# Two-part chunks split at tile 2, stores of the convolution by SyncE, x bias and centring on GpSimd, and the first four mixer products at once

### What is the reference?

```python
def conformer_conv(h, w1, b1, w_dw, b_dw, ln_g, ln_b, w2, b2):
    u = h @ w1 + b1                                  # "pw1": 1024 -> 2048
    a, g = jnp.split(u, 2, axis=-1)
    u = a * jax.nn.sigmoid(g)                        # "glu"
    u = lax.conv_general_dilated(u, w_dw[:, None, :], window_strides=(1,),
        padding=[(CONV_WIDTH - 1, 0)], ...) + b_dw   # "conv", width 31, by channel
    u = jax.nn.silu(layer_norm(u, ln_g, ln_b))       # "st", "rt", "ln"
    return u @ w2 + b2                               # "pw2"

for i in range(DEPTH):
    h = modulate(rms_norm(x, norm_mix_g[i]), sh_m, sc_m)
    y = conformer_conv(h, ...)   # multiscale_pool(h, ...) in layer 1
    x = x + (1.0 + g_m) * y
    h = modulate(rms_norm(x, norm_ffn_g[i]), sh_f, sc_f)
    x = x + (1.0 + g_f) * ((silu(h @ w_gate) * (h @ w_up)) @ w_down)
return rms_norm(x, final_g)
```

### What was edited?

1. The two-part chunks are cut after tile 1 (block 110) rather than after tile 2 (block 158), with buffers of their own for both parts, and the first parts are done earlier in the list.
2. The statistics of tile 0 and the layer norms of tiles 0 and 1 stand ahead of the last two half chunks or among them; the products of tiles 0 and 1 with w2 are put around the second parts in a new function `ramp()`. The products of tiles 2 to 4 follow inside the FFN's work, as before.
3. The first four w2 products of tiles 0 and 1 run at once, chunk by chunk, in four PSUM banks.
4. GpSimd takes the x bias (40 operations, from ScalarE), the centring of all tiles but half of tile 0 (from VectorE) and the squares of three tile passes (from ScalarE). VectorE takes the last 8 convolution evictions.
5. Four temporaries rather than two serve the layer norms of tiles 0 to 1 and the FFN norm of tile 0. The w1 and w2 loads are cut into more pieces.

```diff
-SPLIT = TB0[3]
+SPLIT = TB0[2]
...
+POOL_SQ3 = [("a3", 2), ("a3", 4), ("f0", 1)]
...
-    base += [(oc, j) for js in (TILES[:3], TILES[3:]) for oc in (6, 7) for j in js]
+    base += [(oc, j) for js in (TILES[:2], TILES[2:]) for oc in (6, 7) for j in js]
...
-    for c, at in enumerate(((1, 2), (3, 4), (5, 6), (8, 9), (10, 11), (13, 14), (16, 16), (18, 18))):
+    for c, at in enumerate(((1, 2), (3, 4), (5, 6), (7, 8), (9, 10), (11, 12), (14, 15), (15, 16))):
...
-        after[8 + i // 4].append(t)
+        after[2 + i // 3].append(t)
+    for c in range(NCH):
+        for j in range(2):
+            after[14 + c // 2 if c < 6 else 11 + c].append(("sq", "a3", j, c))
+    after[18] += [("st", "a3", 0), ("mean", 0), ("vr", 0), ("rt", "a3", 0)]
...
-        if i >= 17:
-            out += sq("a3", 0)[2 * (i - 17):2 * (i - 16)]
-    out += [("conv", 6, g, 1) for g in range(NG)] + sq("a3", 0)[6:7] + sq("a3", 1)[:6] + sq("a3", 0)[7:] + lnorm(0)[:2]
-    out += [("mods", 10)]
-    return out + sq("a3", 1)[6:] + [("conv", 7, g, 1) for g in range(NG)]
-
+    return out
+
+
+def ramp():
+
+    ln0, ln1 = ([("ln", j, c) for c in range(NCH)] for j in range(2))
+    out = [("st", "a3", 1), ("mean", 1), ("wt", 0, 0)] + ln0[:1] + [("vr", 1)] + ln0[1:] + [("rt", "a3", 1)]
+    pw2 = with_squares([("pw2", 0, do) for do in range(NCH)], "f0", 0)
+    out += pw2[:8] + [("conv", 6, g, 1) for g in range(NG)] + ln1[:1] + pw2[8:10] + ln1[1:3] + pw2[10:12] + ln1[3:5] + pw2[12:] + ln1[5:]
+    out += [("conv", c, g, 1) for c in (7,) for g in range(NG)] + [("mods", 10), ("ada", 11), ("st", "f0", 0), ("rt", "f0", 0)]
+    pw2 = with_squares([("pw2", 1, do) for do in range(NCH)], "f0", 1)
+    sc = norm("f0", 0)[3:]
+    return out + sc[:5] + pw2[:7] + sc[5:] + pw2[7:]
...
+        def by_pool(k, j, c):
+
+            return k in POOL_SQ or (k, j) in POOL_SQ3
+
+        def by_pool_cen(s):
+
+            return s[1] >= 1 or s[2] % 2 == 1
+
+        def by_dve(s):
+
+            return s[1] == NCH - 1 and s[3] == 1
...
+        def tb_of(s):
+
+            i = TBS_I[s]
+            return (TB + SG)[i % 4] if i < RAMP_TB else TB[i % 2]
...
-                for c in range(1, NCH):
+                for c in range(1, 5):
                     up_load(c)
                     v_store(c - 1)
+                up_load(5)
+                v_store(4)
+                up_load(6)
+                v_store(5)
+                up_load(7)
+                v_store(6)
                 up_load(6, 1)
                 v_store(7)
                 up_load(7, 1)
...
+                def x_bias(s):
...
+                    e.tensor_scalar(xv("f0", j, c), xv("f0", j, c), DER[:, 0, 2, c:c + 1], None, ALU.add).then_inc(pool_xb.sem, 1)
...
+                    if j < 2 and do == 0:
+                        for o in range(4):
+                            bank_free(("pw2", j, o))
+                        for kc in range(NCH):
+                            if j == 0 and kc in (0, 4, 6):
+                                e.wait_ge(d_w2[{0: 0, 4: 2, 6: 1}[kc]], 16)
                             e.wait_ge(act_tb.sem, act_tb.at["ln", j, kc])
...
+                            for o in range(4):
+                                m = e.matmul(cols(bank_of(("pw2", j, o)), n), W2[:, kc, o * 128:(o + 1) * 128], uv("f0", j, kc),
+                                             start=kc == 0, stop=kc == NCH - 1)
```

More of the change, by code:

```diff
@@ L155 @@
     "f1": [(0.01, 0.21, 0.69), (0, 0.25, 0.71), (0.02, 0.18, 0.56), (0.29, 0.34, 0.92), (0.2, 0.5, 0.63)],
-    "stats": [(0, 0), (0.89, 0.89)],
-    "late": [0.96],
+    "late": [0.3],
 }
@@ L225, in order @@
 def order():
-    out = first_order()
-    out += [("rc", "a3", 0), ("w2", 1), ("ada", 11), ("wt", 0, 0)]
+    out = first_order() + ramp()
     before = None
-    first = [("ln", 0, c) for c in range(NCH)]
-    for k in range(NTL + 3):
+    for k in range(3, NTL + 3):
         tracks = []
-        if 2 <= k < NTL + 2:
+        if k < NTL + 2:
             at, lo, hi = PLACE["f0"][k - 2]
             tracks += [(norm("f0", k - 2)[:2], at, at), (norm("f0", k - 2)[2:], lo, hi)]
[L236 to L243, removed]
-            tracks.append(([("mods", 11), ("ada", 12), ("der", 0, "gf")], PLACE["late"][0], PLACE["late"][0]))
+        if k == 3:
+            tracks.append(([("wt", 0, 1)], 0.02, 0.02))
+            tracks.append((sq("a3", 2), 0, 0.08))
+            tracks.append(([("mods", 11), ("ada", 12), ("der", 0, "gf")], PLACE["late"][0], PLACE["late"][0]))
+            tracks.append((lnorm(2)[:2], 0.2, 0.2))
+            tracks.append((lnorm(2)[3:], 0.24, 0.42))
+            tracks.append((sq("a3", 3), 0.42, 0.6))
+            tracks.append((lnorm(3)[:2], 0.64, 0.64))
+            tracks.append((lnorm(3)[3:], 0.7, 1))
+            tracks.append((sq("a3", 4), 0.8, 1))
+        if k == 4:
+            tracks.append((lnorm(4),) + PLACE["ln"][4])
@@ L390, in build_nc @@
         UP = [view(UP_off + i * NG * NB * 2, [NG, NB], BF16) for i in range(3)]
-        UPB = [view(UP_off + 2 * NG * NB * 2 + i * NG * (HALO + NB - SPLIT) * 2, [NG, HALO + NB - SPLIT], BF16) for i in range(2)]
-        MEANT = [view(UP_off if j == 1 else MEAN_off, [NMAX], F32) for j in TILES]
+        UPA_off = [UP_off, UP_off + 2 * NG * NB * 2 - NG * SPLIT * 2]
+        UPA = [view(o, [NG, SPLIT], BF16) for o in UPA_off]
+        UPB_off = [UPA_off[1] - NG * (HALO + NB - SPLIT) * 2, UP_off + 2 * NG * NB * 2]
+        UPB = [view(o, [NG, HALO + NB - SPLIT], BF16) for o in UPB_off]
+        MEANT_off = [UP_off + NMAX * 4, UP_off, MEAN_off, MEAN_off, MEAN_off]
+        MEANT = [view(o, [NMAX], F32) for o in MEANT_off]
+        assert UPB_off[0] >= UP_off + 2 * NMAX * 4 and UP_off + 2 * NMAX * 4 <= UP_off + NG * NB * 2
         SQ1 = view(UP_off + NG * NB * 2, [NCH, NMAX], BF16)
@@ L472, in build_nc @@
         d_wv = sem("d_wv")
-        d_w1h = [[sem("d_w1_%d%s" % (i, h)) for h in "ab"] for i in range(2)]
-        d_w1 = {i: sem("d_w1_%d" % i) for i in (2, 3)}
-        d_w2 = [sem("d_w2_%d" % i) for i in range(2)]
+        d_w1h = [[sem("d_w1_%d%s" % (i, h)) for h in "ab"] for i in range(4)]
+        d_w2 = [sem("d_w2_%d" % i) for i in range(3)]
         d_pw = sem("d_pw")
@@ L489, in build_nc @@
         act_csil = Ev(sem("act_csil"), [0])
-        act_sq = Ev(sem("act_sq"), [s for s in of("sq") if s[1] not in POOL_SQ])
-        pool_sq = Ev(sem("pool_sq"), [s for s in of("sq") if s[1] in POOL_SQ])
+        act_sq = Ev(sem("act_sq"), [s for s in of("sq") if not by_pool(*s[1:])])
+        pool_sq = Ev(sem("pool_sq"), [s for s in of("sq") if by_pool(*s[1:])])
         act_mean = Ev(sem("act_mean"), TILES)
@@ L495, in build_nc @@
         act_sg = Ev(sem("act_sg"), SGS)
-        act_v = Ev(sem("act_v"), of("conv"))
-        act_xb = Ev(sem("act_xb"), of("xb"))
+        act_v = Ev(sem("act_v"), [s for s in of("conv") if not by_dve(s)])
+        dve_v = Ev(sem("dve_v"), [s for s in of("conv") if by_dve(s)])
+        pool_xb = Ev(sem("pool_xb"), of("xb"))
         act_q = Ev(sem("act_q"), of("q"))
@@ L505, in build_nc @@
         act_rs = Ev(sem("act_rs"), of("rt"))
-        dve_cen = Ev(sem("dve_cen"), [s for s in of("ln") if s[1] < 2])
-        pool_cen = Ev(sem("pool_cen"), [s for s in of("ln") if s[1] >= 2])
+        dve_cen = Ev(sem("dve_cen"), [s for s in of("ln") if not by_pool_cen(s)])
+        pool_cen = Ev(sem("pool_cen"), [s for s in of("ln") if by_pool_cen(s)])
         dve_tb = Ev(sem("dve_tb"), TBS)
@@ L578, in part, with tb_before @@
             return (PH * 2 if j == 0 else 0) + i * PH * QB[j], PH * QB[j], Q[(1 + 4 * j + i) % 5]
+        def tb_of(s):
+            i = TBS_I[s]
+            return (TB + SG)[i % 4] if i < RAMP_TB else TB[i % 2]
+        def tb_before(s):
+            i = TBS_I[s]
+            return TBS[i - 4 if i < RAMP_TB else max(n for n in range(i) if tb_of(TBS[n]) is tb_of(s))]
         def band_own(j, i, g, lo=0):
@@ L600, in up_load @@
                     part = c >= 6
-                    e.wait_ge(dve_u.sem, dve_u.at["pw1", c, 2 if part and h == 0 else NTL - 1])
+                    e.wait_ge(dve_u.sem, dve_u.at["pw1", c, 1 if part and h == 0 else NTL - 1])
                     e.wait_ge(dve_mask.sem, dve_mask.at["mask", c])
@@ L663, in w1, with w2 @@
                     src = w1_d[b].rearrange("p (h k c) -> p h k c", h=2, k=NCH)
[L664 to L676, removed]
+                    for h in range(2):
+                        if (b, h) == (3, 1):
+                            e.wait_ge(dve_u.sem, dve_u.at["pw1", 3, 1])
+                        e.dma_start(out=W1[b][h], in_=src[:, h]).then_inc(d_w1h[b][h], 16)
+                def w2(part):
+                    e.wait_ge(pe_pw1.sem, pe_pw1.at["pw1", (1, 3, 6)[part], NTL - 1])
+                    a, b = ((0, 4), (6, 8), (4, 6))[part]
+                    e.dma_start(out=W2[:, a:b, :],
+                                in_=w2_d[:, a * D:b * D].rearrange("p (k c) -> p k c", k=b - a)).then_inc(d_w2[part], 16)
```

(67 more changed lines are left out.)

168 lines of the change are left out of this document (92 added, 76 removed), and 7 rows, old and new, of the table PLACE.

### What did one profiled run look like?

The page is one execution under the profiler, slowest core; times in us unless marked ns, Lnnn a source line. Parts: engine busy times, 40 slices in busy tenths (PEclk is TensorE's granted clock), DMA queues, the critical chain, the costliest instruction groups (busy, mean ns, idle before and its releaser), DMA issues.

```text
span 1341.1 us, 23902 instructions; the slowest of 8 cores (1330.8 to 1341.1 us)
## 1 busy us (share of the span) xinstructions
PE 1262.7 (94%) x8312; PEld 718.8 (54%) x8312; DVE 701.0 (52%) x1179; ACT 539.4 (40%) x987; POOL 103.2 (8%) x143
## 2 busy tenths in 40 slices
PE   2989997789999999999999989999999999999996
PEld 1446664345555555555555655565555555555553
DVE  1356653656645544344345567676444444444766
ACT  2563587887614311111113678774111111113344
POOL 2000000022200000101001212300000000000000
PEclk9999998899999999999999999999999999999999
DMA  9967965870005009659330005315320404000222
GB/s 190 238 116 135 180 107 96 146 119 1 1 1 79 17 11 148 89 93 138 75 62 1 1 1 95 55 42 95 54 42 1 71 1 62 10 1 7 49 96 102
DMA packets 51314, 94.87 MB, mean 71 GB/s; under 512 B 20480, under 2 KB 42112, under 8 KB 43520
## 3 DMA queue, kind: packets, MB, share of 16 engines
q0 software_dynamic: 17968, 74.52, 32.4%
q1 hardware_dynamic: 33232, 18.83, 5.9%
HBM read 144.12 MB, written 8.39 MB: 114 GB/s over the span
## 4 chain that ended last, share of the span: by engine, by line
PE 78%; ACT 6%; DMA 4%; DVE 4%; issue 4%; SPq 3%; POOL 1%; DVEq 0%; ACTq 0%; POOLq 0%
PE ps L922 21%; PE ps L937 21%; PE ps L911 21%; DMA sb<-adaw 3%; PE ps L866 3%; PE ps L869 3%; PE ps L897 2%; PE ps L850 2%; SPq L612 2%; PE ps L952 1%; PE ps L883 1%; DMA sb<-sb 1%; PE ps L818 1%; SPq L621 1%; ACT sb L1035 1%
## 5 line engine op out<-in xcount | busy, mean ns | idle before, releaser
L1345 DVE SCALAR_TENSOR_TENSOR sb<-ps,sb 128x384 f32<-128x384 f32 (+2 forms) x560 | 350.3, 642 | 60.8 <-PE ps L937 26.1
L937 PE MATMUL ps<-sb 128*128 128x384 bf16 (+2 forms) x1760 | 347.3, 337 | 4.5 <-DVE sb L1339 3.6
L922 PE MATMUL ps<-sb 128*128 128x384 bf16 (+2 forms) x1760 | 346.1, 338 | 0.0
L911 PE MATMUL ps<-sb 128*128 128x384 bf16 (+2 forms) x1760 | 343.3, 336 | 0.8 <-DVE sb L1339 0.8
L1141 ACT ACTIVATE sb<-ps 128x384 f32<-128x384 f32 (+2 forms) x220 | 111.6, 508 | 573.3 <-PE ps L911 573.0
L1339 DVE TENSOR_TENSOR sb<-ps,sb 128x384 bf16<-128x384 f32 (+2 forms) x220 | 128.7, 585 | 405.6 <-PE ps L922 379.3
L937 PEld LDWEIGHTS ps<-sb 128*128 128x128 bf16 x1760 | 169.8, 97 | 137.7 <-issue 8.8
L922 PEld LDWEIGHTS ps<-sb 128*128 128x128 bf16 x1760 | 169.1, 97 | 138.2 <-issue 4.0
L911 PEld LDWEIGHTS ps<-sb 128*128 128x128 bf16 x1760 | 168.7, 96 | 135.9 <-issue 1.6
L1035 ACT ACTIVATE sb<-sb 128x384 bf16<-128x384 f32 (+6 forms) x200 | 99.5, 537 | 55.3 <-DVE sb L1345 37.8
L1090 ACT ACTIVATE sb<-sb 128x384 bf16<-128x384 f32 (+2 forms) x120 | 84.2, 723 | 29.2 <-DVE sb L1253 29.0
(11 more groups left out here) (75 smaller groups left out, 701.9 us busy)
## 6 DMA issues: line engine op xcount, KB each, us to landing
sb<-adaw POOLq DMA_DIRECT2D x24, 1024.0 KB, 10.6
sb<-wg POOLq DMA_DIRECT2D x8, 1024.0 KB, 10.3
sb<-wu POOLq DMA_DIRECT2D x8, 1024.0 KB, 16.6
sb<-wd POOLq DMA_DIRECT2D x8, 1024.0 KB, 20.9
sb<-w POOLq DMA_DIRECT2D x4, 1024.0 KB, 10.4
sb<-x POOLq DMA_DIRECT2D x2, 1792.0 KB, 46.8
y<-sb SPq DMA_DIRECT2D x2, 1792.0 KB, 5.7
sb<-sb SPq DMA_DIRECT2D x48, 65.5 KB, 6.8
```

Of the source, the lines that this page charges most:

```text
L911: m = e.matmul(cols(pair_banks(s)[0], n), ring[slot_of(L, p)][0][:, kc, fi * 128:(fi + 1) * 128], uv(k, j, kc), start=kc == 0, stop=kc == ...
L922: m = e.matmul(cols(pair_banks(s)[1], n), ring[slot_of(L, p)][1][:, kc, fi * 128:(fi + 1) * 128], uv(k, j, kc), start=kc == 0, stop=kc == ...
L937: m = e.matmul(bank_of(s)[:, :n], ring[slot_of(L, p)][2][:, fi, do * 128:(do + 1) * 128], z[:, fi, :n], start=fi == 0, stop=fi == nf - 1)
L1345: e.scalar_tensor_tensor(xv(k, j, c), cols(bank_of(s), n), gate, xv(k, j, c), ALU.mult, ALU.add).then_inc(dve_x.sem, 1)
```

### What were the times without the change?

| | |
|---|---|
| median of 3 runs | 1342.8 us (1342.43 to 1345.43) |
| the profiled execution | 1342.85 us |
| its span (slowest core) | 1341.1 us |
| spans of the cores | 1330.8 to 1341.1 us |
| mean granted clock by core | 0.980 to 0.984 |
| TensorE busy | 1262.7 us, 94% |
| VectorE / ScalarE / GpSimd busy | 701.0 / 539.4 / 103.2 us |

### Faster or slower?

New time over old: 1.0164, so slower.

The changed kernel took 1364.8 us (median of 4 runs, 1363.1 to 1365.9) against 1342.6 us before (1342.3 to 1345.4). The ratio is 1.0164 with a 95% interval of 1.0145 to 1.0183: slower by 22 us, where 12 us less were forecast. SyncE issues the stores of the convolution in both kernels, so they are no part of the change.

The account below looks back on a forecast made before the run. TensorE bounds the whole kernel, but where the change acts a chain through SyncE's DMAs, ScalarE and VectorE does. Waits 13 us plus clock 3 minus new idle 4 gave 12 us less: 1331 us, range 1320 to 1343.

Parts of the forecast that it names:

- I count 4 us of new idle there: Ahead of the last pw1 product: tile 0's sums wait for chunk 7's store, behind 8 reload DMAs; 4 us lost.
- The 13 us of waits to be won: Between last pw1 products and full FFN work: 13 us taken from waits of 5.0 (reloads), 5.9 (squares), 5.1 (normed chunks).
- the 16 counted for waits and clock together: Between last pw1 products and full FFN work: gains of 13 us from shorter waits and 3 us from a higher clock.
- The 3 us of clock: From 210 to 300 us: TensorE's granted clock stays high, winning 3 of about 6 us lost to it.
- with fewer gaps: Between last pw1 products and full FFN work: fewer TensorE gaps should keep the clock high, worth 3 us.
- The FFN follows unchanged: Behind the ramp: the FFN was taken to run as before, with no term in the sum.
- GpSimd's slowness: Rival: late store and GpSimd's 40 x biases hold last pw1 products 10 us more, lowering clock; 1347 us; slower at 0.12.
- ScalarE's 725 ns: Norms of tiles 0 and 1: ScalarE's time per chunk, called close to even with four w2 matmuls of a chunk.

### Why was the prediction wrong?

The forecast was 1331 us, 12 us less; the change made the kernel slower, 1364.8 against 1342.6 us. The main cause is that the new order asks the convolution's round trips (SyncE issues a chunk's reload in 8 DMAs, TensorE multiplies, SyncE issues the store in 8 more) to be done earlier than SyncE and the DMA engines can do them. Chunks 3 to 7 and the statistics of tile 0 were pulled forward: a chunk got 10.8 us of TensorE work where it had 13, while SyncE's 16 issues took 10.3 us at best and 13.0 beside weight loads, and a reload took another 2 to 11 us to land. Up to the last pw1 product TensorE's idle time grew by 18.9 us (4.5 and 14.4, medians of the cores) and the time by 26.2, more than the 16.1 us won behind it. Two runs show it: with chunks 3 to 5 one place later in the list the first of the two stretches up to there went from 53.5 back to 45.9 us (44.7 before), and with SyncE issuing chunk 7's store ahead of one reload the kernel took 1355.5 us, 9.3 less. With both, and three passes of squares back on ScalarE, it took 1353.1 and 1353.6 us, so about half of the 22 us is shown so.

Point by point:

- **"I count 4 us of new idle there"**, ahead of the last pw1 product, is the term that failed. The mechanism was named rightly: the sums of tile 0 wait for chunk 7's store, which SyncE issues behind 8 reload DMAs. Its size was not: in that stretch the idle time grew by 14.4 us. The wait for the last square was 8.6 us on the slowest core and 8.1 to 9.8 on the others, a wait of 6.1 us (5.0 to 9.5) for chunk 7's reload came on top, and the granted clock fell from 1.00 to 0.86. The stretch grew by 17.4 us. Moving the sums behind the last product won 2 us (1362.8 us): the wait went with them. The reload's wait was tried by no run of its own. With the chunk cut after tile 1 the last product that feeds it ended at 196.5 us and its convolution was due at 204.0, with 8 issues and their landing in between.
- **Not counted at all** were chunks 3 to 5, which the change also moved forward. The reload of chunk 4 came 8.0 us late on the slowest core (on half of the cores it was chunk 3's, 3.9 to 5.3 us late), and that stretch grew by 8.8 us, of which 2.2 are products that moved into it. SyncE was already busy issuing for nearly all of this stretch in the kernel before, which its timeline would have shown.
- **The 13 us of waits to be won** behind the last pw1 product were too many: the idle time there fell by 5.7 us, from 18.6 to 12.9. The wait for reloaded second parts did go. The wait for normed chunks fell from 5.1 to 3.1 us. The wait for squares was not won but moved ahead of the last pw1 product and grew. And VectorE came to be waited for, 2.6 us for the variance of tile 1 and 2.5 us for the evictions that it took from ScalarE. That this stretch became 16.1 us shorter, close to the 16 counted for waits and clock together, is in large part luck: 6.7 us are the sums of tiles 0 and 2 and 32 small modulation products, done in other stretches.
- **The 3 us of clock** came in that stretch, where the granted clock rose from 0.82 to 0.87, some 3 us by what is left of the 16.1. Over the whole kernel "with fewer gaps" was wrong: there were more gaps, and ahead of it the clock fell from 1.00 to 0.94 and 0.86.
- **"The FFN follows unchanged"** was wrong by 12.5 us, from the first gate product to the last w2 product. Of these 3.7 are the work that moved there, and the idle time grew by 5.5. On the slowest core the waits are 3.3 us for a weight load, 2.9 us of a gate product for the FFN norm of tile 1, 2.1 us for VectorE and 0.7 us for the norm of tile 2 (3.2 us on three cores). In the kernel before the norm of tile 2 ran from 276.8 us, beside the first gate product at 278.6; in the changed one it started at 310.7, 18 us behind the gate product at 292.9. With three passes of squares back on ScalarE the late weight load was mended (10.2 us earlier) and the time stayed (1364.0 and 1366.7 us). So the load is not the cause; which of the late norms is was not tried, and it stays open.
- **GpSimd's slowness** was the rival named for a slower result, together with the late store. What it does to the time through its 40 biases did not happen here: with the x bias back on ScalarE the changed kernel took 1363.4 us. On the kernel before, the same move alone cost 10 us (1352.0 against 1341.7 us), so it is no free move either. That rival was priced at 1347 us; the kernel came out 18 us above that, with late reloads and a longer FFN stretch that it did not hold.
- **What GpSimd does to VectorE** was in no term. The norm's multiplication on VectorE took 891 ns rather than 611 while GpSimd centred beside it, so the chunks came slower than ScalarE's 725 ns, with which the prediction compared four products. What this costs in time was not tried by itself.

Open is how the rest of the 26.2 us splits between SyncE's issue and the landing of the DMAs. With the stores issued by ScalarE one core got some 21 us of it back (span 1340.5 us), while others waited up to 11.5 us for a last store to land. The changed kernel also issues its w2 loads in three pieces at other times, beside the late reloads; putting them elsewhere was not tried, nor was the cut after tile 1 by itself.

### What carries over to other kernels?

Before moving steps forward to fill a gap, write down the time per unit of every queue that the steps go through, the DMA-issuing engine too, and add the landing: here 16 issues a chunk were 10.3 us at best and 13.0 beside weight loads, and a landing 2 to 11 us more, against 10.8 us of work to hide them. A gap behind a chain of round trips is filled by work that doesn't need the chain, not by asking the chain for its result earlier; if a wait only moves when its consumer is moved, look at the order of issue ahead of it. What is taken out of a ramp must be looked for on both sides of it, by landmarks of the work and not by slices of time, and as idle time rather than length, since work changes sides too.

### What did the runs show of the hardware that was not expected?

GpSimd's addition of one value per partition is slower than its two-input operations. The group of the changed kernel, from the lines of 120 to 215 us:

```profile
L802 POOL TENSOR_SCALAR sb<-sb 128x448 f32<-128x448 f32 (+2 forms) x40 | 74.2, 1871 | 0.3
```

The mean of 1871 ns holds some long ones, up to 4047 ns, all of them beside VectorE's 128x1280 multiplications for the convolution matrices. With VectorE idle, the addition on 128x448 took 1392 ns and GpSimd's subtraction of two 128x448 tiles with f32 output 1001 ns. The Trainium skill, "GPSIMD Engine Reference", section "Engine selection", calls one-input operations roughly line-rate on this engine and two-input ones about half as fast as VectorE; for this operation the measurement says otherwise, and it decides. ScalarE did the same bias in 627 ns in the kernel before.

The other way round, VectorE's operations between places in SBUF stretch beside GpSimd's: its multiplication of the norm from at most 626 ns to 881 to 1425, and a small 128x48 operation from 240 ns with the x bias on ScalarE to 438 with it on GpSimd, as means. Its updates of x with a w2 product, which read PSUM, did not: 601 to 683 ns with GpSimd beside them or not.

A DMA of 16 partitions between two places in SBUF, the last of its batch of 8, landed 2.0 us after its issue (26 KB, DMA share 0.41) in the kernel before and 11.17 us after it (65 KB, share 1.04 to 1.07) in the changed kernel; 26 KB took 3.07 us there and 9.85 us (share 0.93) with the stores on ScalarE. The issue alone takes 0.55 to 0.65 us in a quiet stretch, on SyncE and on ScalarE alike, and up to 2.6 us while the engines are full.
